# Order of the first loads, and copies shared out over two attention stages, in a hybrid decoder layer on eight cores

**Profiler page.** The page is one execution under the profiler, slowest core; times in us unless marked ns, Lnnn a source line. Parts: engine busy times, 40 slices in busy tenths (PEclk is TensorE's granted clock), DMA queues, the critical chain, the costliest instruction groups (busy, mean ns, idle before and its releaser), DMA issues.

```text
span 3676.1 us, 49881 instructions; the slowest of 8 cores (3668.9 to 3676.1 us)
## 1 busy us (share of the span) xinstructions
PE 3603.9 (98%) x18824; PEld 1720.8 (47%) x18824; DVE 1395.7 (38%) x2082; ACT 1047.9 (29%) x1688; POOL 242.1 (7%) x405
## 2 busy tenths in 40 slices
PE   7979999999999999999999999999999999999999
PEld 3434445544554455544444444444444444444444
DVE  4335334434344513324444444201135555553001
ACT  3522245324652457413222222100032222221000
POOL 0101101100001000000000000000000000000000
PEclk9989999999999999999999999999999999999999
DMA  9996997598438864497444444667975444445665
GB/s 192 153 133 165 178 153 119 141 189 147 86 85 204 146 112 92 104 218 184 75 85 71 74 84 72 144 120 131 188 191 105 73 72 80 79 71 96 120 121 109
DMA packets 82555, 455.85 MB, mean 124 GB/s; under 512 B 9232, under 2 KB 9488, under 8 KB 38544
## 3 DMA queue, kind: packets, MB, share of 16 engines
q0 software_dynamic: 47616, 348.15, 55.1%
q1 hardware_dynamic: 34560, 104.28, 9.7%
q10 hardware_dynamic: 144, 0.22, 0.0%
HBM read 727.35 MB, written 50.33 MB: 212 GB/s over the span
## 4 chain that ended last, share of the span: by engine, by line
PE 94%; DMA 3%; DVE 1%; issue 1%; ACT 0%; another core or an unknown queue 0%; POOL 0%; DVEq 0%; SPq 0%; ACTq 0%; POOLq 0%
PE ps L357 88%; PE ps L891 5%; DMA sb_wr<-w_c 1%; PE ps L412 1%; DMA sb_wr<-w_b 1%; DVE sb_scr L363 1%; DMA sb_wr<-w_t 0%; ACT sb_scr L360 0%; DMA sb_big<-x 0%; DVE sb_scr L372 0%; DVE sb_big L363 0%; PE ps L691 0%; DVE sb_rr L737 0%; DVE sb_big L372 0%
## 5 line engine op out<-in xcount | busy, mean ns | idle before, releaser
L357 PE MATMUL ps<-sb_big,sb_wr 128*128 128x512 bf16 x9216 | 2054.2, 380 | 27.4 <-DMA sb_wr<-w_c 21.9
L357 PEld LDWEIGHTS ps<-sb_big,sb_wr 128*128 128x128 bf16 x9216 | 894.1, 98 | 1070.3 <-issue 42.6
L357 PE MATMUL ps<-sb_wr,sb_big 128*128 128x512 bf16 x4864 | 1057.7, 380 | 2.3 <-DMA sb_wr<-w_t 2.3
L357 PEld LDWEIGHTS ps<-sb_wr,sb_big 128*128 128x128 bf16 x4864 | 475.4, 98 | 571.8 <-issue 5.6
L372 DVE SCALAR_TENSOR_TENSOR sb_scr<-ps,sb_pp,sb_scr 128x1023 f32<-128x1023 f32 x352 | 451.3, 1282 | 564.4 <-ACT sb_scr L360 545.1
L360 ACT ACTIVATE sb_scr<-ps,sb_pp 128x1024 f32<-128x1024 f32 x176 | 212.0, 1205 | 918.6 <-PE ps L357 918.6
L360 ACT ACTIVATE sb_scr<-ps 128x512 bf16<-128x512 f32 (+3 forms) x768 | 375.8, 546 | 284.0 <-PE ps L357 271.5
L363 DVE TENSOR_TENSOR sb_scr<-ps,sb_scr 128x512 f32<-128x512 f32 x64 | 44.2, 692 | 553.6 <-PE ps L357 552.1
L891 PE MATMUL ps<-sb_big,sb_wr 128*128 128x512 bf16 x1024 | 224.3, 379 | 0.0
L360 ACT ACTIVATE sb_scr<-sb_big 128x512 bf16<-128x512 f32 (+2 forms) x101 | 69.7, 690 | 453.2 <-DVE sb_big L372 447.6
L357 PE MATMUL ps<-sb_scr,sb_big 128*128 128x512 bf16 (+3 forms) x640 | 179.3, 347 | 9.2 <-ACT sb_scr L360 8.7
(11 more groups left out here) (93 smaller groups left out, 1217.1 us busy)
## 6 DMA issues: line engine op xcount, KB each, us to landing
sb_wr<-w_up POOLq DMA_DIRECT2D x88, 1024.0 KB, 9.8
sb_wr<-w_c POOLq DMA_DIRECT2D x82, 1024.0 KB, 10.7
sb_wr<-w_t POOLq DMA_DIRECT2D x48, 1024.0 KB, 14.0
sb_wr<-w_dn POOLq DMA_DIRECT2D x40, 1024.0 KB, 12.7
sb_wr<-w_b POOLq DMA_DIRECT2D x32, 1024.0 KB, 10.0
sb_wr<-c_s POOLq DMA_DIRECT2D x30, 1024.0 KB, 8.3
sb_big<-x SPq DMA_DIRECT2D x32, 512.0 KB, 30.0
h_s<-sb_big SPq DMA_DIRECT2D x32, 512.0 KB, 15.4
```

What stands on the lines that cost most here:

```text
L357: S.add("pe", lambda e: e.matmul(out, lhsT=lhsT, rhs=rhs, start=start, stop=stop, **kw), reads=reads, writes=[PS(bank)])
```

**Timings so far.**

| what | value |
|---|---|
| time, median of 3 runs | 3699.12 us (3678.46 to 4313.88) |
| profiled execution, own time | 3677.86 us |
| profiled execution, span of the slowest core | 3676.1 us |
| spans of the eight cores | 3668.9 to 3676.1 us |
| PE busy | 3603.9 us (98%) |
| DVE, ACT, POOL busy | 1395.7, 1047.9, 242.1 us |
| mean granted TensorE clock | 0.997 |
| PE in the chain of work that ended last | 94% |
| DMA in that chain | 3% |
| PE's waits for slabs from `w_c`, whole span | 21.9 us in 5 waits |

**Task.**

```python
a = rms_norm(h, norm1_g[l])
z = a @ w_in[l]                                   # (B, S, 9216)
q, k, v, u, sv, gates = jnp.split(z, split_points, axis=-1)
q = apply_rope(rms_norm(q, q_norm_g[l]), cos, sin)
k = apply_rope(rms_norm(k, k_norm_g[l]), cos, sin)
o = diff_attention(q, k, v, lam)                  # causal, 8 heads, two softmax maps each
o = rms_norm(o, subln_g[l]) * (1.0 - lam_init)
att_branch = o.reshape(bsz, seq, ATT_WIDTH) @ w_att_out[l]
sgu = spatial_gating(gelu(u), gelu(sv), ...)      # chunks of 128 tokens
sgu_branch = sgu @ w_sgu_out[l]
g_att, g_sgu = jnp.split(jax.nn.sigmoid(gates + b_gate[l]), N_BRANCHES, axis=-1)
h = h + (g_att * att_branch + g_sgu * sgu_branch) @ w_out[l]
c = rms_norm(h, norm2_g[l])
up = causal_dwconv(c @ w_up[l], conv_w[l], conv_b[l])
gate_ff, val_ff = jnp.split(up, 2, axis=-1)
h = h + (gelu(gate_ff) * val_ff) @ w_down[l]
```

**Patch.** Slab 0 is asked for without a wait. Chunk 1 of x waits for chunk 0 to land (chunks 2 and 3 stand behind it on the same engine). Slab 1 waits for chunk 2, slab 2 for chunk 3 (before: for the slab of its kind that filled slot 0). Each chunk of tile 0 is normalised, transposed and multiplied with slab 0 in turn. Of the eight copies, four are asked for in the first attention (0 to 3) and four in the second (4 to 7), one beside every other `gs` slab; before, it was six (beside `gs0` to `gs5`) and two. In the merge of tile 0, `ga4` and `ga5` are thus read as float32, as `ga6` and `ga7` already were.

```diff
@@ wplan, per tile ti @@
             for b in range(8):
-                k = b if ti == 0 else b + 6
-                if ti < 2 and k < (6 if ti == 0 else 8):
+                if ti < 2 and b % 2 == 0:
+                    k = 4 * ti + b // 2
                     extra[len(plan)] = [(k, wc_d[12 + k, 0])]
                 wplan(f"gs{b}", wc_d[20 + b, 0], 16, 256)
...
-                    if ti == 0 and b >= 6:
+                    if ti == 0 and b >= 4:
                         wplan(f"ga{b}", wc_d[12 + b, 0], 16, 256)
                     else:
                         wcached(f"ga{b}", b, 16, 256)
@@ first loads @@
         for c in range(4):
             t, k = x0(c)
-            dma(t, x_d[c * 128:(c + 1) * 128, :], [], k, ("x0", c))
+            dma(t, x_d[c * 128:(c + 1) * 128, :], x0(0)[1] if c == 1 else [], k, ("x0", c))
...
-        hold.update({0: x0(1)[1], 1: x0(3)[1], 2: [("w", 0)], 3: [("w", 1)]})
+        hold.update({1: x0(2)[1], 2: x0(3)[1], 3: [("w", 1)]})
@@ hook ahead of chunk c of the first product @@
         def first_hook(hf, c):
-            if hf == 0 and c == 0:
-                cs_load(0, "sp")
-                rows0(0)
-                rows0(1)
-                for k in range(3):
-                    T1(k, 0, SL0[k])
-                    T1(k, 1, SL0[k])
-                    if k < 2:
-                        rows0(k + 2)
-                dma(cst[:, 0:1024], wT_d, [("w", 3)], KB(O_TS, 2048), "c3")
-                dma(cst[:, 1024:1280], lamb_d, [], KB(O_TS + 2048, 512), "c4")
-                dma(b2[:].rearrange("p a b -> p (a b)"), bs_d, [], ["b2"], "c2")
-            elif hf == 0 and c == 2:
-                T1(3, 0, SL0[3])
-                T1(3, 1, SL0[3])
+            if hf == 0:
+                rows0(c)
+                T1(c, 0, SL0[c])
+                T1(c, 1, SL0[c])
+                if c == 0:
+                    cs_load(0, "sp")
+                    dma(cst[:, 0:1024], wT_d, [("w", 3)], KB(O_TS, 2048), "c3")
+                    dma(cst[:, 1024:1280], lamb_d, [], KB(O_TS + 2048, 512), "c4")
+                    dma(b2[:].rearrange("p a b -> p (a b)"), bs_d, [], ["b2"], "c2")
```

**Estimate beforehand.** TensorE was taken to bound the kernel nearly everywhere except the start and the first attention. The terms 13 + 5 + 4 - 1 = 21 us off 3678 us; it predicted 3658 us, range 3640 to 3682 us.

**After the run.** Run time stayed within half a per cent, down by 0.49%.

| | before | after |
|---|---|---|
| time, median of 12 runs | 3677.81 us | 3661.57 us |
| ratio, 95% interval | | 0.9951 [0.9935, 0.9967] |
| span of the slowest core, profiled | 3676.1 us | 3658.5 us |
| spans of the eight cores, profiled | 3668.9 to 3676.1 us | 3648.3 to 3658.5 us |

The change makes the kernel 0.49% faster, 18 us, and the interval leaves out 1.

A forecast was written before the change was run, and what follows sets the result against it.

The forecast's parts named there:

- 13 us of waits: First attention: with two copies gone, 13 us of PE's 21.9 us of waits for `gs` slabs go.
- 5 us of clock: First attention: about half of the 10 us that the low granted clock (0.89 and 0.81) costs is won, 5 us.
- two copies fewer at 7.4 us each: First attention: each copy moves 1.05 MB at about 142 GB/s, so 15 us less DMA work stands ahead of awaited slabs.
- the step that failed: Start: slab 0 asked for earlier lets the first product begin earlier; 4 us won, not the full 13.68 us.
- 1 us at most for `ga4` and `ga5`: Merge 0: reading them as float32 gives back 1 us at most, the DMA share being 0.59 in its first stretch.
- the second attention to be free: Second attention: two more copies there cost nothing, since the DMA share is 0.32.
- the largest term: First attention: 13 us fewer PE waits for `gs` slabs because two copies leave the stage.
- The way to a slower kernel: Start and first attention: slab 0 delays chunk 1 and later slabs, queue stays full; costs some 8 us, 3686 us; no own chance.

**Why the prediction was right, and which terms were off.**

**The main cause.** The time fell by 18 us (ratio 0.9951, interval 0.9935 to 0.9967) because in the first attention fewer copies from memory to memory stand, in GpSimd's DMA queue, ahead of the `gs` slabs that TensorE needs there. TensorE's waits for those slabs fell from 21.9 to 5.7 us on the slowest core of either profile (20.6 to 4.6 us in the mean of the cores), and the stage, from the first `gs` eviction to the first of the merge, from 146.6 to 124.3 us. With the new places of the copies alone the kernel was as fast as with the whole change (0.9952, interval 0.9930 to 0.9975); with the new start alone the stage took 144.0 us (mean of the cores) against 143.8 us before, and its waits stayed at 21.0 us (mean; before 20.6 us).

**The first attention: right, and larger.** The prediction took 13 us of waits and 5 us of clock, 18 us. On the slowest cores it was 16.2 us of waits (21.9 to 5.7) and, of the 22.4 us by which the stage shrank, 6.2 us more. Much of that is probably clock: the granted clock over the two stretches where it had been 0.89 and 0.81 is now 1.00 and 0.93. By the forecast's own way of pricing it (busy time times what the clock lacks) the low clock cost 10 us before and 2.8 us after, 39.67 us at 0.93, an estimate. The Trainium skill, in "TensorE: Matmul & The Clock Gate", section "What's actually happening", says that the array's clock has two states, 2.4 GHz when busy and 1.2 GHz after idling. The traces agree: at the start of the changed kernel eight equal products take 3.57 us once and 1.89 us 6 us later, and in the attention, with the longest wait down from 7.1 to 4.8 us, the mean clock rises.

**Its reason was half right.** The prediction priced two copies fewer at 7.4 us each. Copies side by side in front, four instead of six, took 15.6 us off the stage (144.0 to 128.4 us), waits and clock together. That is near the 15 us of DMA work and a little less than the 18 us forecast: TensorE no longer waited at `gs5` and `gs6`, the slabs behind the two copies that left. The prediction left out the spacing: one copy beside every other `gs` slab instead of beside the first four is worth another 6.0 us in the stage (128.4 to 122.4 us), since it takes away the waits at `gs3` and `gs4`. So that the stage came out above the forecast is the work of a term that the forecast did not have. And two copies did not have to leave the stage: with four spaced beside the `gs` slabs and two behind them, the kernel moved the bytes of before in that stage (19.1 MB through GpSimd's queue, 19.2 before, 17.0 in the changed kernel) and was as fast as the changed one (0.9947, interval 0.9928 to 0.9967), because the DMA engines are only a third busy from 276 to 300 us in the changed kernel. Ahead of `gs3`, `gs5` and `gs7` stood 3, 5 and 6 copies before; they are 2, 3 and 4 now.

**The start: the step that failed.** The prediction counted 4 us won at the start. Nothing was won: the first `gs` eviction comes 0.5 us later (mean of the cores; 1.0 us between the slowest ones). It had said itself that the DMA engines' total work stays the same, but then let a gain through. By 28 us they have moved 6.54 MB, and 6.57 MB before. What slab 0 gets, the other loads lack: the 320 KB of matrices for the transpositions, asked for right behind chunk 0 in both kernels, can be used only at 15.0 instead of 10.3 us (means of the cores), and chunk 1, which now also waits for chunk 0, lands at 20.2 instead of 13.2 us. So the first product starts 8.0 us earlier (19.58 instead of 27.58 us), while the last group with slab 0 starts only at 36.96 us, behind the last chunk, its transposition and its eviction. The Trainium skill, in "DMA: Bandwidth & Descriptors", section "Queues, rings and completion order", says that each DMA engine takes turns between the queues that have work; the trace agrees: with slab 0 on GpSimd's queue, those matrices on SyncE's came 4.7 us later, though fewer chunks of x were under way beside them. The two halves of the new start were also tried one at a time: the new loads alone bring the first `v` eviction 3.2 us later, the new order of work alone 6.2 us later, both together 0.5 us. The prediction looked at when the first product can begin; what counts is when the last one can.

**What was given back.** The prediction took 1 us at most for `ga4` and `ga5` read as float32 in merge 0. It is 3.0 us on the slowest core (73.4 to 76.4 us), 1.1 us in the mean: two new waits for the float32 slabs, 1.2 and 1.4 us, make most of it. The forecast had read the DMA share from 300 to 350 us, 0.59, of which only the last 22 us lie in the merge; from 370 to 401 us, its end, the share was 1.01 already before. With the two slabs in bfloat16 again, the merge took 73.4 us on every core. Another 0.9 us come after the merge's last mark, 0.8 us of it at the slab right behind (a wait of 1.03 instead of 0.27 us).

**A row from the wrong stage.** The prediction held the second attention to be free because of a DMA share of 0.32 from 1040 to 1080 us. That stretch lies in the third tile's attention. The second runs, before, from 562 to 701 us (first `gs` eviction to first eviction of the merge), and its share from 562 to 600 us is 1.01. The conclusion still stood, since it took 139.2 us both before and after on the slowest cores, but only with the copies spaced: with four copies side by side there, TensorE waited 1.4 us for a slab, its clock fell to 0.96 from 580 to 620 us, the stage took 142.5 us, and all that follows merge 0 took 2.9 us longer than in the changed kernel.

**The sum.** Forecast 13 + 5 + 4 - 1 = 21 us; on the slowest cores it was 22.4 - 1.0 - 3.0 - 0.9 = 17.5 us of the profile's 17.6. The mechanism of the largest term was right; that the total came out so near is in part luck, since a stage that gained 4 us more than forecast met a start that gained nothing and a merge that gave back 3 us. The way to a slower kernel that the forecast named, a late chunk 1 and with it late slabs and a queue as full as before, came true only in its first and last step: chunk 1 is late and the queue is as full (share 1.01), but TensorE runs without a break from 36.96 us on, and what fills the queue is now the slabs that it needs.

What stays open: how much of the extra 6.2 us in the stage is the clock and how much are smaller waits was not separated by a run. Nor was, at the start, what chunk 1 loses to slab 0 from what it loses by waiting for chunk 0: no run has the one without the other. The stages were measured in one profiled execution of each kernel.

**What to carry to other kernels.**

When a queue that feeds the critical engine also carries work that nobody waits for yet, count for each needed transfer how many of the others stand ahead of it, not how many bytes the stage moves: moving two of them behind the last needed slab was worth as much as taking them out of the stage, and spacing the rest was worth 6.0 us against 15.6 us for two fewer. At a start that is bound by the DMA engines, as here, asking earlier for one load delays others, small ones on which everything waits among them; look at when the last piece can be worked on. And find a stage by marks in the timeline before a row is taken to speak for it.

**What the runs showed that was not expected.**

- The halves of the new start do not add: 3.2 us and 6.2 us late by themselves, 0.5 us together.
- Starting late costs less at the end than at the start. With the order alone the first eviction is 6.2 us late, and the cores end 4.2 us later (3677.4 against 3673.2 us, means), since the first attention, bound by its slabs, is 1.8 us shorter (142.0 us; TensorE's waits there are 19.0 instead of 20.6 us).
- At the start, with gaps between the chunks, TensorE multiplies slowly for a while. In the changed kernel the eight products of chunk 1 take 3.57 us and those of chunk 2 take 1.89 us, about the ratio of the two clocks of 2.4 and 1.2 GHz; the granted clock of 28 to 36 us is 0.72:

```profile
28.00:36.00 8.00, 6.87 (x46) 3.88 (x44) 4.79 (x5) 0.91 (x4) 0.00 (x0) 0.72 0.98 144
```

- The first products of the kernel before were slow too, most of them (16 in 5.93 us at 27.58 us, against the eight in 1.89 us), though the granted clock from 28 to 36 us reads 1.00. At the start of this profile the durations say more than that column.
